# Two panels of 256 columns as one product of 512 in a hybrid decoder layer, and the first parts of x in halves

### What does this kernel compute?

```python
h = rmsnorm(x, g_pre)                         # x: 1024 tokens x 1024
u = h @ w_in                                  # 5 x 512 columns of the mLSTM, 2 x 4 gates, 6 x 256 of the others
(q_m, k_m, v_m, o_m, z_m, i_m, f_m,
 q_s, k_s, v_s, z_s, q_c, z_c) = jnp.split(u, split_idx, axis=-1)
...
h_m = mlstm_chunkwise(q_m2, k_m2, v_m, i_m + i_bias, f_m + f_bias)
y_m = sigmoid(o_m) * head_rmsnorm(h_m, g_mlstm_head) * silu(z_m)
h_s = stick_breaking_attention(q_s, k_s, v_s)
y_s = head_rmsnorm(h_s, g_sb_head) * silu(z_s)
kv = rmsnorm(mem, g_mem) @ w_mem_kv
h_c = memory_cross_attention(q_c, *jnp.split(kv, 2, axis=-1))
y_c = head_rmsnorm(h_c, g_mem_head) * silu(z_c)
y = jnp.concatenate([y_m, y_s, y_c], axis=-1) @ w_out
return x + rmsnorm(y, g_post)
```

### What does the change do?

The panels' homes move into one tensor, so that two panels can be read as one operand of 2 x 256 columns with a constant distance; five products (q_s and q_c, z_s and z_c, o and z of both mLSTM pairs, the output's third and fourth panel) then run as 24 matmuls of 512 columns, not as 48 of 256. Some panels swap homes or places in the order for that (q_s/q_c, z_s/z_c, o_m1/z_m1). The slices 0 to 3 of x arrive, and are split, as two halves of 512 tokens each, the first two slices of the k_s weights as parts of their own, and the warm-up has 20 matmuls, not 24. Late in the kernel the third state sum of the second pair of heads stands behind the own scores and a third of the last value product, and ScalarE copies that state's values before it splits the panel out1.

```diff
@@ -43,9 +43,9 @@
-HOME = {"k_s": "S0", "mem_k": "S1", "mem_v": "S2", "v_s": "T", "k_m0": "S1", "q_s": "S2", "q_c": "S0", "q_m0": "S2",
-        "v_m0": "S0", "k_m1": "S1", "q_m1": "S2", "z_c": "K", "z_s": "T", "v_m1": "S0", "o_m0": "S2", "z_m0": "K",
-        "o_m1": "T", "z_m1": "S1", "out2": "S2", "out3": "K", "out0": "H0", "out1": "H1"}
+HOME = {"k_s": "S0", "mem_k": "S1", "mem_v": "S2", "v_s": "T", "k_m0": "S1", "q_c": "S2", "q_s": "S0", "q_m0": "S2",
+        "v_m0": "S0", "k_m1": "S1", "q_m1": "S2", "z_s": "K", "z_c": "T", "v_m1": "S0", "o_m0": "S2", "z_m0": "K",
+        "z_m1": "T", "o_m1": "S1", "out2": "S2", "out3": "K", "out0": "H0", "out1": "H1"}
...
@@ -78,9 +78,13 @@
-X_PARTS = [(0, slice(0, HALF)), (0, slice(HALF, S))] + [(k, slice(0, S)) for k in range(1, KT)]
-WARM_UP = 24
+X_PARTS = [(k, slice(HALF * n, HALF * n + HALF)) for k in range(4) for n in range(2)]
+X_PARTS += [(k, slice(0, S)) for k in range(4, KT)]
+KS_PARTS = [slice(0, 1), slice(1, 2), slice(2, 4), slice(4, 6), slice(6, 8)]
+WARM_UP = 20
...
@@ -132,19 +136,17 @@
-        w_hi_of, w_lo_of, w_raw_of = {}, {}, {}
-        def panel_at(home, reg, name, width=PW):
-            n = KT * width * 4
-            w_hi_of[home] = place(again(reg), f"{name}_hi", [P, KT, width], F32R)
-            w_lo_of[home] = place(again(reg, n), f"{name}_lo", [P, KT, width], F32R)
-            w_raw_of[home] = place(again(reg, n), f"{name}_raw", [P, KT, width])
-        for i in range(3):
-            panel_at(f"S{i}", r_slots[i], f"w{i}")
-        panel_at("VS", r_t, "wvs", VSW)
-        panel_at("T", r_t, "wt")
-        panel_at("K", r_kst, "wk")
+        HOMES = ("S0", "S1", "S2", "K", "T")
+        w_regions = (*r_slots, r_kst, r_t)
+        homes = place({"at": r_slots[0]["base"], "end": r_t["end"]}, "w", [P, len(HOMES), 2, KT, PW], F32R)
+        w_raw_of = {home: place(again(reg, PANEL), f"w_raw_{home}", [P, KT, PW]) for home, reg in zip(HOMES, w_regions)}
+        wvs = place(again(r_t), "wvs", [P, 2, KT, VSW], F32R)
+        w_raw_of["VS"] = place(again(r_t, KT * VSW * 4), "wvs_raw", [P, KT, VSW])
+        def two_panels(names, i, k):
+            a, b = (HOMES.index(HOME[n]) for n in names)
+            return homes[:, a:b + 1:b - a, i, k, :]
...
@@ -484,13 +486,14 @@
-            def product(dst, stat, move, passes, panel, first=0, end=3 * KT):
+            def product(dst, stat, move, passes, panels, first=0, end=3 * KT):
                 for n in range(first, end):
                     i, j, k = passes[n]
-                    if n == 0 and panel != "k_s":
-                        wait_high(panel)
-                    if n == LOW and panel != "k_s":
-                        wait_low(panel)
+                    for panel in panels:
+                        if n == 0 and panel != "k_s":
+                            wait_high(panel)
+                        if n == LOW and panel != "k_s":
+                            wait_low(panel)
                     last = pe.matmul(dst, stat(i, k), move(j, k), start=(n == 0), stop=(n == 3 * KT - 1))
...
@@ -508,18 +511,25 @@
                 open_group(name)
-                for a, panel in enumerate(panels):
-                    n = VSW if panel == "v_s" else PW
-                    last = product(bank(BANK[name], n, PW * a), lambda i, k: src[i][:, k, P * t:P * t + P],
-                                   lambda j, k: w_part(panel, j)[:, k, 0:n], WEIGHTS_MOVE, panel)
-                last.then_inc(pj_done, 1)
+                n = VSW if panels == ("v_s",) else PW
+                product(bank(BANK[name], n), lambda i, k: src[i][:, k, P * t:P * t + P],
+                        lambda j, k: w_part(panels[0], j)[:, k, 0:n], WEIGHTS_MOVE, panels).then_inc(pj_done, 1)
+            def own_tokens(name, panels, first=0, end=3 * KT):
+                if first == 0:
+                    open_group(name)
+                last = product(bank(BANK[name]).rearrange("p (a n) -> p a n", a=2), lambda i, k: htp[i][:, k, PRIOR:S],
+                               lambda j, k: two_panels(panels, j, k), WEIGHTS_MOVE, panels, first, end)
+                if end == 3 * KT:
+                    last.then_inc(pj_done, 1)
...
                 last = product(bank(BANK[name], PW), lambda i, k: htp[i][:, k, P * t:P * t + P],
-                               lambda j, k: w_part(panel, j)[:, k, :], WEIGHTS_MOVE, panel, KT * part, KT * part + KT)
+                               lambda j, k: w_part(panel, j)[:, k, :], WEIGHTS_MOVE, (panel,), KT * part, KT * part + KT)
                 if part == 2:
...
@@ -539,11 +549,11 @@
             for k in range(KT):
-                if k % 2 == 0:
-                    pe.wait_ge(ks_hi, k // 2 + 1)
+                pe.wait_ge(ks_hi, 1 + max(n for n, ks in enumerate(KS_PARTS) if ks.start <= k))
                 for i, ready in enumerate((hi_done, lo_done)):
                     for half in range(2):
-                        pe.wait_ge(ready, k + 2 if k else half + 1)
+                        pe.wait_ge(ready, 1 + max(n for n, (m, tok) in enumerate(X_PARTS)
+                                                     if m == k and tok.start <= HALF * half))
                         for a in range(2):
...
@@ -765,7 +775,7 @@
-            tokens("q_sc", ("q_s", "q_c"), OWN)
+            own_tokens("q_sc", ("q_s", "q_c"))
...
@@ -861,20 +871,17 @@
             values(1, 5)
             turn_keys(1, 3)
+            own_scores(1)
+            token_part("v_m1_6", "v_m1", 6, 0)
             add_state(1, 2)
-            own_scores(1)
-            values(1, 6)
-            open_group("oz1")
-            tokens_of = lambda a, panel, first, end: product(
-                bank(BANK["oz1"], PW, PW * a), lambda i, k: htp[i][:, k, PRIOR:S],
-                lambda j, k: w_part(panel, j)[:, k, :], WEIGHTS_MOVE, panel, first, end)
-            tokens_of(0, "o_m1", 0, KT)
+            token_part("v_m1_6", "v_m1", 6, 1)
+            token_part("v_m1_6", "v_m1", 6, 2)
+            own_tokens("oz1", ("o_m1", "z_m1"), 0, KT)
             add_state(1, 3)
             own_values(1)
-            tokens_of(0, "o_m1", KT, LOW)
+            own_tokens("oz1", ("o_m1", "z_m1"), KT, LOW)
             inter(1)
-            tokens_of(0, "o_m1", LOW, 3 * KT)
-            tokens_of(1, "z_m1", 0, 3 * KT).then_inc(pj_done, 1)
+            own_tokens("oz1", ("o_m1", "z_m1"), LOW)
...
@@ -883,11 +890,9 @@
                     for n, (i, j) in enumerate(PASSES):
-                        for a, panel in enumerate(("out2", "out3")):
-                            ins = pe.matmul(bank(BANK["out_b"], PW, PW * a), y_part(k, i), w_part(panel, j)[:, k, :],
-                                            start=(first and k == ks[0] and n == 0 and a == 0),
-                                            stop=(last_of_all and k == ks[-1] and n == 2 and a == 1),
-                                            skip_group_check=True)
+                        ins = pe.matmul(bank(BANK["out_b"]).rearrange("p (a n) -> p a n", a=2), y_part(k, i),
+                                        two_panels(("out2", "out3"), j, k), start=(first and k == ks[0] and n == 0),
+                                        stop=(last_of_all and k == ks[-1] and n == 2))
                 return ins
...
@@ -923,9 +928,9 @@
-            for n in range(KT // 2):
-                ks = slice(2 * n, 2 * n + 2)
-                act.dma_start(w_raw("k_s")[:, ks, :], w_ks[n]).then_inc(s_ks[n], 16)
+            for n, ks in enumerate(KS_PARTS):
+                src = w_ks[ks.start // 2][:, ks.start % 2:ks.start % 2 + ks.stop - ks.start, :]
+                act.dma_start(w_raw("k_s")[:, ks, :], src).then_inc(s_ks[n], 16)
...
@@ -956,17 +961,15 @@
                 act.wait_ge(s_ks[n], 16)
-                ks = slice(2 * n, 2 * n + 2)
+                ks = KS_PARTS[n]
                 func(w_part("k_s", 0)[:, ks, :], w_raw("k_s")[:, ks, :], ACT.Copy).then_inc(ks_hi, 1)
...
             act.wait_ge(s_par, 16)
-            for n in range(3):
+            for n, (k, tok) in enumerate(X_PARTS):
+                if n and tok.start == 0 and k in [ks.start for ks in KS_PARTS]:
+                    keys_high([ks.start for ks in KS_PARTS].index(k))
                 x_high(n)
-            for n in range(1, KT // 2):
-                keys_high(n)
-                x_high(2 * n + 1)
-                x_high(2 * n + 2)
             high("mem_k")
...
@@ -1129,7 +1132,7 @@
-            high("o_m1")
+            high("z_m1")
...
@@ -1140,7 +1143,7 @@
-            high("z_m1")
+            high("o_m1")
...
@@ -1150,8 +1153,8 @@
             turned_high(2, yt_m[0], PW, 0)
+            copy_values(1, 6, V_ORDER[6])
             high("out1")
-            copy_values(1, 6, V_ORDER[6])
             copy_values(1, 7, V_ORDER[7])
...
@@ -1197,9 +1200,9 @@
-                if k and k % 2 == 0 or k == KT - 1:
+                if tok.stop == S and (k and k % 2 == 0 or k == KT - 1):
...
-                    dve.wait_ge(ks_hi, m + 1)
```

(41 more changed lines are left out.)

### What did one profiled run look like?

One profiled execution on the slowest core, in us unless ns is written; L12 is line 12 of the kernel. 1 busy time (PEld: TensorE's weight loads), 2 busy tenths in 40 slices (PEclk: granted clock), 3 DMA queues, 4 the chain that ended last, 5 costly groups with the idle time before them and its releaser, 6 DMA issues.

```text
span 246.6 us, 3980 instructions; the slowest of 8 cores (244.7 to 246.6 us)
## 1 busy us (share of the span) xinstructions
PE 237.0 (96%) x1635; PEld 215.8 (88%) x1635; DVE 157.7 (64%) x238; ACT 117.1 (47%) x156; POOL 22.8 (9%) x34
## 2 busy tenths in 40 slices
PE   7989999999999999999999999999999999989990
PEld 7848899999999777988899999889989999989880
DVE  0369649358998549549997995457969982215213
ACT  2566787348363394332265290405266637620321
POOL 4000000000000000000000000000000008994000
PEclk9999999999999999999999999999999999999998
DMA  6999999986027900000295316500486998600002
GB/s 133 298 311 367 319 330 340 317 306 194 0 54 173 264 24 0 0 0 3 69 300 144 106 66 190 151 3 0 126 217 167 195 263 235 165 0 1 3 0 85
DMA packets 9377, 36.50 MB, mean 148 GB/s; under 512 B 1040, under 2 KB 3088, under 8 KB 6800
## 3 DMA queue, kind: packets, MB, share of 16 engines
q1 hardware_dynamic: 8640, 35.17, 48.7%
q10 hardware_dynamic: 720, 1.08, 1.7%
HBM read 34.68 MB, written 0.52 MB: 143 GB/s over the span
## 4 chain that ended last, share of the span: by engine, by line
PE 90%; DMA 5%; DVE 1%; SPq 1%; ACT 1%; issue 1%; DVEq 0%
PE ps L494 67%; DMA x_raw<-in_x_t 5%; PE ps L640 3%; PE ps L736 3%; PE ps L887 2%; PE ps L896 2%; PE ps L651 2%; PE ps L632 1%; PE ps L620 1%; PE ps L655 1%; PE ps L724 1%; PE ps L619 1%; PE ps L684 1%; SPq L376 1%; DVE ht L1183 1%
## 5 line engine op out<-in xcount | busy, mean ns | idle before, releaser
L494 PE MATMUL ps<-ht,w_hi 128*128 128x512 f32 x192 | 49.4, 400 | 1.0 <-ACT ht L923 0.7
L494 PEld LDWEIGHTS ps<-ht,w_hi 128*128 128x128 f32 x192 | 34.5, 188 | 10.2 <-DVE ht L1183 1.6
L494 PE MATMUL ps<-w_hi,ht 128*128 128x256 f32 x320 | 42.7, 285 | 0.0
L494 PEld LDWEIGHTS ps<-w_hi,ht 128*128 128x128 f32 x320 | 40.0, 191 | 0.2
L923 ACT ACTIVATE w_hi<-w_raw 128x2048 fp32r<-128x2048 f32 (+1 forms) x17 | 27.4, 1609 | 16.6 <-DMA w_raw<-in_w_in 6.8
L1194 DVE TENSOR_TENSOR w_lo<-w_raw,w_hi 128x2048 fp32r<-128x2048 f32 x12 | 27.5, 2288 | 7.5 <-ACT w_hi L923 6.8
L494 PE MATMUL ps<-ht,w_lo 128*128 128x512 f32 x96 | 24.1, 395 | 0.0
L464 POOL TENSOR_TENSOR w_lo<-w_raw,w_hi 128x512 fp32r<-128x512 f32 x4 | 5.0, 1290 | 200.6 <-ACT w_hi L923 200.6
L494 PE MATMUL ps<-w_lo,ht 128*128 128x256 f32 x160 | 22.5, 283 | 0.0
L494 PEld LDWEIGHTS ps<-ht,w_lo 128*128 128x128 f32 x96 | 17.7, 188 | 3.8 <-issue 0.3
L494 PEld LDWEIGHTS ps<-w_lo,ht 128*128 128x128 f32 x160 | 20.6, 192 | 0.0
(11 more groups left out here) (261 smaller groups left out, 393.7 us busy)
## 6 DMA issues: line engine op xcount, KB each, us to landing
w_raw<-in_w_in SPq DMA_DIRECT2D x10, 1024.0 KB, 6.7
x_raw<-in_x_t SPq DMA_DIRECT2D x7, 512.0 KB, 13.8
w_raw<-in_w_mem_kv SPq DMA_DIRECT2D x2, 1024.0 KB, 22.0
xr<-in_x SPq DMA_DIRECT2D x2, 1024.0 KB, 28.8
xr<-in_x SPq DMA_DIRECT2D x1, 2048.0 KB, 17.2
wk_raw<-in_w_in SPq DMA_DIRECT2D x2, 1024.0 KB, 9.2
wt_raw<-in_w_in SPq DMA_DIRECT2D x2, 1024.0 KB, 7.5
x_raw<-in_w_out SPq DMA_DIRECT2D x2, 1024.0 KB, 7.6
```

The lines of the kernel that those rows point to most:

```text
L494: last = pe.matmul(dst, stat(i, k), move(j, k), start=(n == 0), stop=(n == 3 * KT - 1))
```

### How long did it take before?

| what | us |
|---|---|
| time, median of 3 runs | 250.71 (250.44 to 250.90) |
| the profiled execution's own time | 248.32 |
| its span, slowest core (all cores 244.7 to 246.6) | 246.6 |
| TensorE busy (matmuls) | 237.0 (96%) |
| VectorE busy | 157.7 (64%) |
| ScalarE busy | 117.1 (47%) |
| GpSimd busy | 22.8 (9%) |

### Did it help?

New time over old: 0.993, so faster.

| | before | with the change |
|---|---|---|
| time, median of 11 runs side by side, us | 250.71 | 249.86 |
| ratio of the fast executions | 1 | 0.993, 95% interval 0.9904 to 0.9956 |
| the profiled execution's own time, us | 248.32 | 249.30 |

The kernel became faster by 0.7%: the ratio puts it at 248.95 us, 1.76 us under 250.71 us, where 2.4 us were forecast.

What follows compares the result with a forecast made beforehand. TensorE was taken to bound the kernel from 18.2 us on, busy in 96% of the span. Gains of 1.2 + 0.75 + 0.15 + 0.3 = 2.4 us gave 248.3 us, range 247.3 to 249.8.

Steps and rivals of the forecast that it cites:

- The wide products: Five paired products: each trades 48 narrow matmuls for 24 wide ones, saving 0.24 us on TensorE's chain, 1.2 us in all.
- The late stage: Ahead of the late state sums: value copy first and other products before the sums remove TensorE's idle time, about 0.75 us.
- the state's copy: The wide last product, between copying the state and its use, hides another 0.15 us.
- The start: TensorE's wait for the low part of x: halves shorten that chain; at most some 0.45 us kept, 0.3 us counted.
- The step that failed: At the start: halves shorten the chain to x's low part; 0.3 us counted, at most 0.45 us unless memory-token transfers land sooner.
- the way to the other side: Three extra transfers and shorter rows delay later landings by 3 us; memory tokens hold TensorE at 33 us; about 251.3 us.

### Why the forecast of a gain was right, and one of its terms wrong

**The main cause.** The gain of 0.7% comes from TensorE's own list: five products of two 256-column panels run as 24 matmuls of 512 columns each, not as 48 of 256, and the third state sum of the second pair no longer waits for a copy that stood behind a panel split. With these two and the start as before, the kernel took 0.9916 of the time before (0.9902 to 0.9930), a gain of 2.1 us beside 1.76 us of the whole change; the intervals overlap. TensorE is busy 96% of the span and heads the chain of waits, so what leaves its list leaves the time. Its rows show the same on every core that ran at the full clock: from the rows' norm factors to the first product with a state 111.44 us for 112.05 us before, from the transposed gates to the transposed output of the first mLSTM pair 23.39 for 23.68 us, from there to the output projection 14.42 for 15.39 to 15.91 us, and the output projection 11.64 for 11.87 us. That is 2.1 to 2.6 us behind the start, and the forecast had 2.1 us there.

**The wide products: right, a little small.** The forecast gave 0.24 us to each and 1.2 us to the five. Alone they gained 1.4 us (0.9945, 0.9922 to 0.9969), and by TensorE's rows 1.5 us on cores with the same wait ahead of the state sum. A row of 8 matmuls of 512 columns and one product is 7.31 us where it was 7.60 us, so 0.29 us per product, and one wide matmul over two pieces takes 0.228 us (7.31 less 8 x 0.23, over 24), no more than one over one piece. The saving is the fixed part of a matmul: two of 0.120 us against one of 0.228 us, 12 ns for each that is gone. The Trainium skill, "TensorE: Matmul & The Clock Gate", section "Wait — 56ns, not 53.3ns?", states a floor of about 2.5 ns per matmul at the full clock; by it 24 matmuls fewer would save an estimated 0.06 us per product. The rows here show 0.29 us, and the measurement decides.

**The late stage: right, where a panel split stood in the way.** The forecast counted 0.75 us for the wait ahead of the state sum and 0.15 us for the state's copy. The wait is gone from the changed kernel's rows. With the wide products alone the stretch from the transposed output of the first pair to the output projection takes 15.05 us on five cores and 15.3 to 16.0 us on three; with the late order it is 14.42 us on every core, 0.6 to 1.6 us less. The forecast had read its wait from the slowest core. In the profile of before three cores wait 0.77 to 0.90 us, where the panel landed late and its split began at 214.3 to 214.6 us. On the other five the split began earlier and TensorE idles 0.39 us, which the profile puts down to nothing that it shows; on core 2 the copy waited for TensorE and not for the split:

```profile
214.17 1.92 ACT L923 ACTIVATE ht<-x_raw 128x2048 fp32r<-128x2048 f32 x1
...
216.34 0.47 ACT L923 ACTIVATE v_m<-ps,rsx 128x256 f32<-128x256 f32 x1 [0.25 <-PE ps L494]
...
216.91 1.13 PE L736 MATMUL ps<-v_m,kw 128*128 128x129 f32 x8 [0.39 <-issue]
```

The late order takes these 0.39 us too, because other products now stand ahead of the sum. Putting the old order back into a kernel with the wide products moved the ratio from 0.9916 to 0.9945, some 0.7 us; these two ran on different chips and their intervals overlap. What the state's copy gave by itself was not measured alone.

**The start: the gain did not come.** The forecast let the halves shorten the chain of splits and counted 0.3 us of gain. The start alone took 1.0015 of the time before (0.9996 to 1.0034), which leaves no room for 0.3 us (0.12%) and does not show a loss either. The step that failed took the arrival of x as given and shortened only what follows it. The transfers moved instead. SyncE issues 12 transfers, not 9; in the chain of waits of the changed kernel slice 4 of x, the ninth transfer and the first of a whole slice, is issued at 5.32 us and lands at 17.76 us. Averaged over cores and profiles, slice 4 was split at 17.5 us with halves (four profiles) and 17.0 us without (four), and the memory tokens were reached at 33.9 us against 33.4 us. What counts is the latest core, since the slowest of eight sets the time: 34.8 to 36.1 us with halves, 33.7 to 34.4 us without, in one execution of each kernel. The lateness took two forms. One is a hole in TensorE's work, on one core 2.31 us ahead of slice 4, behind which the granted clock was 0.51 (1.2 GHz); a stretch at 1.2 GHz in the keys is on 5 of the 32 cores with halves and on none of the 32 without. The other is memory-token weights that landed only at 27.3 us, so that TensorE waited 0.72 us for the tokens' low parts at 34.8 us. This second form is the way to the other side that the forecast had named, at 3 us; it came with about a quarter of that, on one core of one execution. The runs do not show it to be the halves' doing: averaged over cores and profiles, ScalarE began to split these weights at 25.3 us with halves and 25.1 us without. How much the halves cost is not settled. Taking them out of the change, with 20 warm-up matmuls, gave 0.9895 against 0.9927 with them, 0.6 us between the medians; on another chip, with 24 warm-up matmuls, the kernel took 0.9904 with the halves and the first weights in two parts, and 0.9916 with the start as before, which is the other way. Both pairs of intervals overlap. Whether the four warm-up matmuls fewer cost anything stays open too.

**The granted clock.** In the profile of the changed kernel two cores of one die fell to 0.81 from 29 to 50 us and two from 39 to 54 us, the cores of the other die from 41 to 47 us, and two of the first die once more from 195 to 210 us. On the core that ended last this cost 3.2 us, which made its profiled execution slower than that of before, and from the two profiles alone it would have been blamed on the denser products. The same kernel on a later occasion had a clock of 1.00 from 8 to 238 us on all cores and the ratio 0.9927, so the runs do not show it to be a cost of the change. Both kernels took longer where the 0.81 was seen: before 250.71 us against 247.74 us on the later occasion, the change 249.86 against 246.08 us. All eleven timed runs of the change there have a mean clock of 0.96 to 0.985 on the cores of one die. That the kernel before met the same low clock there is likely but not shown, since its timed runs there have no clock on record. The start alone, on a third occasion, showed none of it. The Trainium skill, "TensorE: Matmul & The Clock Gate", section "Seeing it yourself", describes a peak-current limit that holds a whole die at 13/16 of the clock (81.2%). The level agrees with the 0.81 here; the pairs of one die that fell 10 us apart do not fit a limit on the whole die. Why it came on that occasion and in no profile of the later ones was not tried.

**The sum.** Forecast: 1.2 + 0.75 + 0.15 + 0.3 = 2.4 us. Measured: 1.4 from the products, 0.7 from the late order, 0.4 lost at the start (1.0015 of 247.95 us), 1.7 us in all, beside 1.76 us for the whole. Each of these has an interval of about half a microsecond or more to either side, so that they meet this closely is in part luck.

### What carries over to other kernels?

Where TensorE heads the chain of waits, count matmuls as well as columns: laying two operands at a constant distance, so that one matmul moves both, was worth 0.29 us per 24 pairs, 12 ns for each matmul that is gone, and the runs show no price for reading two pieces. A cut of a transfer into halves lets work begin on a smaller piece, but the queue issues more pieces (12, not 9, here); look where the first undivided piece lands, on the latest of the cores, before you count a gain. A profile that is slower than the runs beside it should be read for its granted clock first.

### What did the runs show of the hardware that was not expected?

The same kernel took 250.71, 247.95 and 247.74 us on three occasions, the last two on two different chips, 1.2% apart, which is more than the whole change; the ratios of the change on two of them agree (0.993 and 0.9927). A stretch in which TensorE was never idle (38 to 54 us) ran at a granted clock of 0.83 on one occasion and 1.00 on another. And a hole of 2.31 us in the keys was followed by some 3 us at about half the clock: the eight matmuls behind it took 3.58 us where eight later ones of the same shape took 1.98 us, so that the hole cost more than its length. Its length alone does not tell: behind a hole of 2.18 us in another run the clock stayed at 1.00, behind one of 1.87 us it fell to 0.54.
